# Differential-attention mixer: when VectorE mixes the two maps, splits weights and takes roots

### What is the reference?

```python
def diff_attention_mixer(h, mem, w_in, lq1, lk1, lq2, lk2, subln_g, mem_norm_g, w_mem_kv, w_out, lam_init):
    B, S, _ = h.shape
    proj = h @ w_in
    q, k, v, qm = jnp.split(proj, [DA_WIDTH, 2 * DA_WIDTH, 3 * DA_WIDTH], axis=-1)
...
    o = diff_attention(q, k, v, lam, lam_init, subln_g).astype(h.dtype)
    om = memory_attention(qm, mem, mem_norm_g, w_mem_kv).astype(h.dtype)
    return jnp.concatenate([o, om], axis=-1) @ w_out

# in diff_attention, for each block of 128 queries:
        s = jnp.einsum('bqhmd,bkhmd->bhmqk', q_blk, k).astype(F32) * scale + bias[None, :, None]
        p = jax.nn.softmax(s, axis=-1)
        a = (p[:, :, 0] - lam * p[:, :, 1]).astype(v.dtype)
        return jnp.einsum('bhqk,bkhe->bqhe', a, v)
# and over all of it:
    o = rms_norm(o, subln_g) * (1.0 - lam_init)
```

### Which lines change?

VectorE's loop now does, in step s, the maxima of unit s, the mixing of unit s-1 and then the split of the weight piece. Before, it did the maxima of unit s, the split, and the mixing of unit s. TensorE's scores of unit s now wait for the copy of the scores of a two-map unit before it, in place of its exponentials. The root of each pair's mean squares is made on VectorE by shifts, integer arithmetic and three refining steps, in place of a square root on ScalarE and a reciprocal on VectorE. ScalarE takes one square root of an unused value at the end of its loop. The function for the root was in the second block and is moved up with a width of its own; its callers there pass their width.

```diff
--- before.py
+++ after.py
@@ -367,6 +367,17 @@
         vec.wait_ge(rooted.sem, rooted.at(1))
         vec.reciprocal(ssq, ssq).then_inc(inverted.sem, inverted.one())
 
+    def inverse_root_vector(x, width):
+
+        bits, y, z = STI[:, 8:8 + width].bitcast(I32), STI[:, 12:12 + width], stat(width)
+        chained(vec.tensor_scalar(bits, x.bitcast(I32), 1, None, ALU.arith_shift_right))
+        chained(vec.tensor_scalar(y.bitcast(I32), bits, -1, 0x5f3759df, ALU.mult, ALU.add))
+        y = y.bitcast(F32)
+        for k in range(3):
+            chained(vec.scalar_tensor_tensor(z, y, -0.5, y, ALU.mult, ALU.mult))
+            chained(vec.tensor_tensor(z, z, x, ALU.mult))
+            chained(vec.scalar_tensor_tensor(y if k < 2 else x, z, 1.5, y, ALU.add, ALU.mult))
+
     DIAG = GC[:, 0, :].rearrange("p (t n) -> p t n", t=TT)
 
     def keep_busy(n, count, ops):
@@ -636,7 +647,8 @@
             maps, h = UNITS[s]
             pe.wait_ge(evac.sem, evac.at({2: (2, 2, 6, 6, 9, 9)[h], 1: 4}[maps]))
             if s:
-                pe.wait_ge(exped.sem, exped.at(groups[s]))
+                read = maxed if UNITS[s - 1][0] == 2 else exped
+                pe.wait_ge(read.sem, read.at(groups[s]))
             for m in range(maps):
                 for q, w, c in segments(s):
                     if maps == 2:
@@ -802,10 +814,6 @@
             n = sum(w for _, w, _ in segments(s))
             act.copy(pt[s % 2][:, 0:n], bank(2)[:, 0:n]).then_inc(p_copied_a.sem, p_copied_a.one())
 
-        def root_scalar(i):
-            act.wait_ge(averaged.sem, averaged.at(i + 1))
-            act.activation(ssqs[i], ssqs[i], ACT.Sqrt).then_inc(rooted.sem, rooted.one())
-
         def turned_pair(j):
             return bank(TURNED[j]).rearrange("p (k t) -> p k t", k=2)
 
@@ -846,13 +854,11 @@
                     W.scalar_high(splits[AHEAD[s]])
                 if s in HALVES and HALVES[s][-1] == 1:
                     piece_scalar(HALVES[s][0])
-                if s in (5, 9):
-                    root_scalar((5, 9).index(s))
                 if s == 6:
                     high_scalar(0)
                 if s == 9:
                     high_scalar(1)
-            root_scalar(2)
+            act.activation(idle, idle, ACT.Sqrt).then_inc(step_a.sem, step_a.one())
             high_scalar(2)
             high_scalar(3)
             W.scalar_high(dense_w + 1)
@@ -930,11 +936,10 @@
                     last = vec.tensor_tensor_reduce(XN[:, t, k * P:(k + 1) * P], mine, mine, 1.0, 0.0, ALU.mult, ALU.add,
                                                     ssqs[i][:, 2 * t + k:2 * t + k + 1])
             chained(last)
-            vec.tensor_scalar(ssqs[i], ssqs[i], 1.0 / P, EPS, ALU.mult, ALU.add).then_inc(averaged.sem, averaged.one())
+            chained(vec.tensor_scalar(ssqs[i], ssqs[i], 1.0 / P, EPS, ALU.mult, ALU.add))
 
         def scale_rows_vector(i):
-            vec.wait_ge(rooted.sem, rooted.at(i + 1))
-            chained(vec.reciprocal(ssqs[i], ssqs[i]))
+            inverse_root_vector(ssqs[i], 4)
             for t in range(TT):
                 part = O[:, t, 2 * i * P:(2 * i + 2) * P].rearrange("p (h e) -> p h e", h=2)
                 vec.tensor_tensor(part, part, spread(ssqs[i][:, 2 * t:2 * t + 2], P), ALU.mult).then_inc(rows_v.sem, rows_v.one())
@@ -956,10 +961,10 @@
             for s in range(N + 2):
                 if 1 <= s < N:
                     weights_vector(s)
+                if 1 <= s <= N:
+                    combine_vector(s - 1)
                 if s in AHEAD:
                     W.vector_low(splits[AHEAD[s]])
-                if s < N:
-                    combine_vector(s)
                 if s == 4:
                     squares_vector(0, 2)
                 if s == 5:
...
```

More of the change, by code:

```diff
@@ L2549, in compressed_add_vector @@
             vec.wait_ge(gated.sem, gated.n)
[L2551 to L2560, removed]
         def gating_norm_vector():
@@ L2570, in gating_norm_vector @@
             chained(vec.tensor_scalar(variance, mv2.rearrange("p (t k) -> p t k", t=TT)[:, :, 1], EPS, None, ALU.add))
-            inverse_root_vector(variance)
+            inverse_root_vector(variance, TT)
         def gating_rows_vector(t):
@@ L2594, in gating_vector @@
             chained(vec.tensor_scalar(ssq, ssq, 1.0 / 512, EPS, ALU.mult, ALU.add))
-            inverse_root_vector(ssq)
+            inverse_root_vector(ssq, TT)
             half_rows_vector(ssq)
```

### What does the profiler show before the change?

How to read it: one execution, slowest core, us unless ns; L and a number is a source line. 1 busy time by engine, 2 the same in 40 slices (tenths; PEclk the granted TensorE clock), 3 DMA queues, 4 the chain that set the end, 5 groups by cost and what they waited for, 6 DMA issues and landing times.

```text
span 2440.9 us, 33155 instructions
## 1 busy us (share of the span) xinstructions
PE 2312.1 (95%) x13436; PEld 2015.0 (83%) x13437; DVE 1781.1 (73%) x2261; ACT 1321.5 (54%) x1445; POOL 0.2 (0%) x5
## 2 busy tenths in 40 slices
PE   5979999988999999999999999989899999989998
PEld 5868999987888888888888888777799989769997
DVE  2255555774889898989898989864588874568885
ACT  3353334543776777777777777744443344444333
POOL 0000000000000000000000000000000000000000
PEclk9989999998999999999999999999899999989999
DMA  4422554322999999999998999942145544224541
GB/s 184 149 104 104 188 178 155 135 87 94 363 365 346 351 355 359 361 345 360 349 361 347 362 341 357 365 171 103 68 153 188 190 163 147 104 87 152 190 183 77
DMA packets 78816, 551.80 MB, mean 226 GB/s; under 512 B 9834, under 2 KB 10632, under 8 KB 12484
## 3 DMA queue, kind: packets, MB, share of 16 engines
q1 hardware_dynamic: 76062, 541.32, 59.2%
q10 hardware_dynamic: 2598, 8.30, 1.0%
HBM read 548.54 MB, written 1.05 MB: 225 GB/s over the span
## 4 chain that ended last, share of the span: by engine, by line
PE 81%; DVE 8%; ACT 5%; DMA 4%; issue 2%; ACTq 0%; DVEq 0%
PE banks L147 23%; PE banks L149 22%; PE banks L148 22%; DVE weights_low L131 3%; DMA weight_ring<-in_moe_ff 3%; ACT weights_high L121 3%; PE banks L1633 1%; PE banks L627 1%; PE banks L403 1%; PE banks L375 1%; PE banks L2165 1%; PE banks L2196 1%; PE banks L1723 1%; PE banks L1215 1%; DVE hidden_columns_low L447 1%
## 5 line engine op out<-in xcount | busy, mean ns | idle before, releaser
L131 DVE TENSOR_TENSOR weights_low<-weight_ring,weights_high 128x2048 fp32r<-128x2048 f32 x500 | 1142.9, 2290 | 304.6 <-ACT weights_high L121 295.0
L121 ACT CAST weights_high<-weight_ring 128x2048 fp32r<-128x2048 f32 x500 | 953.5, 1908 | 145.6 <-PE banks L149 121.7
L147 PE MATMUL banks<-weights_high,hidden_columns_high 128*128 128x512 f32 (+1 forms) x1560 | 569.2, 365 | 21.1 <-DVE hidden_columns_low L2608 5.9
L149 PE MATMUL banks<-weights_high,hidden_columns_low 128*128 128x512 f32 (+1 forms) x1560 | 555.0, 356 | 0.0
L148 PE MATMUL banks<-weights_low,hidden_columns_high 128*128 128x512 f32 (+1 forms) x1560 | 554.0, 355 | 0.0
L147 PE MATMUL banks<-hidden_columns_high,weights_high 128*128 128x256 f32 x1280 | 365.9, 286 | 10.5 <-DVE statistics L564 8.6
L149 PE MATMUL banks<-hidden_columns_high,weights_low 128*128 128x256 f32 x1280 | 364.7, 285 | 0.0
L148 PE MATMUL banks<-hidden_columns_low,weights_high 128*128 128x256 f32 x1280 | 364.7, 285 | 0.0
L147 PEld LDWEIGHTS banks<-weights_high,hidden_columns_high 128*128 128x128 f32 x1560 | 300.6, 193 | 63.3 <-issue 15.2
L149 PEld LDWEIGHTS banks<-weights_high,hidden_columns_low 128*128 128x128 f32 x1560 | 299.8, 192 | 40.7
L148 PEld LDWEIGHTS banks<-weights_low,hidden_columns_high 128*128 128x128 f32 x1560 | 300.7, 193 | 35.7
(11 more groups left out here) (390 smaller groups left out, 1936.1 us busy)
## 6 DMA issues: line engine op xcount, KB each, us to landing
weight_ring<-in_moe_ff SPq DMA_DIRECT2D x336, 1024.0 KB, 5.6
weight_ring<-in_conv_ff SPq DMA_DIRECT2D x66, 1024.0 KB, 4.8
weight_ring<-in_dense_ff SPq DMA_DIRECT2D x33, 1024.0 KB, 4.8
weight_ring<-in_w_in SPq DMA_DIRECT2D x18, 1024.0 KB, 4.8
weight_ring<-in_b_w_in SPq DMA_DIRECT2D x13, 1024.0 KB, 4.8
weight_ring<-in_a_w_in SPq DMA_DIRECT2D x10, 1024.0 KB, 6.7
weight_ring<-in_cmp_w SPq DMA_DIRECT2D x8, 1024.0 KB, 4.8
weight_ring<-in_w_o SPq DMA_DIRECT2D x8, 1024.0 KB, 4.9
```

Source lines behind the costliest of these rows:

```text
L121: act.copy(self.high[:, s % PARTS, :], self.raw[:, c % RAWS, :]).then_inc(self.high_made.sem, self.high_made.one())
L131: vec.tensor_tensor(self.low[:, s % PARTS, :], self.raw[:, c % RAWS, :], f32(self.high[:, s % PARTS, :]), ALU.subtract).then_inc(self.low_ ...
L147: pe.matmul(to, lh, rh, start=first, stop=False)
L149: return pe.matmul(to, ll, rh, start=False, stop=last)
```

### How long did it take before?

| what | before |
|---|---|
| device time, median of 3 runs | 2439.27 us (2436.83 to 2443.55) |
| the profiled execution's own time | 2442.18 us |
| span of the profiled execution | 2440.9 us |
| TensorE matmuls busy | 2312.1 us (95%) |
| VectorE busy | 1781.1 us (73%) |
| ScalarE busy | 1321.5 us (54%) |
| mean granted clock of TensorE | 0.972 of full speed |
| units of the first mixer, from the first scores to the last sum into the residual | about 92 to 207 us |
| TensorE's wait for exponentials before scores, 60 to 230 us | 0.3 us, once |

### Did it help?

The edit cost 0.53% of the run time.

| what | before | after |
|---|---|---|
| device time, median of 7 runs each | 2443.07 us (2436.83 to 2444.18) | 2455.19 us (2451.24 to 2458.93) |
| ratio, after to before | | 1.0053, 95% interval 1.0040 to 1.0066 |
| span of the profiled execution | 2440.9 us | 2457.6 us |
| from the first scores of the mixer to its first sum into the residual | 112.52 us (92.50 to 205.02) | 126.06 us (92.19 to 218.25) |
| mean granted clock of TensorE, 92 to 207 us | 0.90 | 0.81 |

The kernel became slower by 12.1 us in the medians. In the profiled executions the mixer alone is 13.5 us longer (126.06 - 112.52). The work behind it is the same, and the rest of the two spans differs by some 3 us. Single executions of the changed kernel differ by up to 7.7 us, and the profiled one was its longest.

What follows compares the result with a forecast made beforehand. The first mixer was taken as a chain whose gain or loss reaches the kernel's end whole. Turn and root terms summed to 11.4 us, with perhaps 1 us for clock near 12: 2451 us, range 2443 to 2458.

Steps and rivals of the forecast that it cites:

- The mechanism as foreseen: First mixer: the mixing follows the split, an older finish and the next maxima, so TensorE's turns wait for maxima and mixing.
- The terms of the sum: Added time at the mixer's turns of units 0, 1, 4, 5, 7, 8 and the pair, 11.4 us in sum.
- The clock: TensorE in the mixer: longer pauses are followed by matmuls at the lower clock, perhaps 1 us more.
- The roots: Mixer's pairs: roots removed from ScalarE give back next to nothing; the second vector root costs 0.6 us net, the third is hidden.
- The way to the other side: Mixer: earlier exponentials pull casts and splits ahead, shortening 18.5 us of waits by 8 us, giving 2431 us; faster 0.05.

### Why was the prediction right?

The mixer works through ten units, its heads. For each, TensorE makes scores, VectorE finds the row maxima, ScalarE takes exponentials, VectorE mixes the two maps of a unit into one (the mixing), and TensorE turns the map, right behind the next unit's scores. The split is VectorE's work on a weight piece, behind ScalarE's cast of it, and the finish is VectorE's scaling of a unit's values. The pair is the second pair of heads, whose rows TensorE turns once VectorE has taken their root and scaled them.

**The main cause.** Putting the mixing of a two-map unit behind the next unit's scores and maxima made the kernel slower. In the old kernel with nothing else changed, this order gave 2452.9 us against 2441.6, ratio 1.0043 (1.0029 to 1.0057). It lengthened the mixer by 12.1 of the 13.5 us that the whole change cost. With the mixing put back and all else of the change kept the kernel took 2443.2 us, ratio 1.0002 (0.9992 to 1.0011). The whole change is at 1.0053 (1.0040 to 1.0066).

**The mechanism as foreseen.** The prediction said that the split still came ahead of the mixing of the same unit, that a finish and the next maxima now came in between, and that TensorE, which turns a map right behind the next unit's scores, would wait for both. TensorE's wait for mixed maps rose from 12.2 us in four waits to 20.2 us in six. Units 1 and 8, which had been turned without a wait, now waited 1.91 us each, behind 0.69 us of maxima and the four operations of the mixing. Most telling is VectorE itself ahead of unit 1's mixing: its exponentials were done, and VectorE was idle for 3.89 us, because the maxima in front of the mixing needed scores that TensorE began only in the last 1.2 us of that time.

**The terms of the sum.** Predicted for units 0, 1, 4, 5, 7, 8 and the pair: 1.1, 2.0, 2.7, 1.3, 1.7, 2.0 and 0.6 us, 11.4 us in all. TensorE's timelines give, in stretches from turn to turn, 1.1, 1.4, 4.1, 1.1, 2.8, 2.3 and 0.6 us, and 0.2 us behind them. The waits alone grew by 1.91 us for unit 1, 2.58 for unit 4, 1.72 for unit 7 and 1.91 for unit 8, each within 0.15 us of its term; the 4.1 us also hold the slower matmuls behind unit 1. Two terms fit the stretch but not the wait. Unit 0's wait grew by 1.50 us, where 1.1 was forecast. Unit 5's wait shrank by 1.57 us, from 3.99 to 2.42, where 1.3 us more was forecast: its stretch grew by 1.1 us all the same, because the matmuls ahead of the wait ran 2.56 us longer.

**The clock was sized too small.** The prediction gave it about 1 us. Over the whole mixer TensorE was busy 94.66 us in place of 89.53 with the same matmuls, 5.1 us more, at a mean granted clock of 0.82 in place of 0.89. Of these 5.1 us, 2.56 us lie behind unit 4's turn, where the clock fell from 1.00 to 0.50, and most of that was absorbed. The chain over ScalarE and VectorE came last there, and unit 5's wait shrank instead. With discarded matmuls in the waits, which kept that stretch at 1.00, the way to the next turn was still 10.01 us, against 10.36. Some 2.6 us are left, most of them in two stretches. In the stretch behind unit 1's turn the granted clock fell from 1.00 to 0.78 and the same work took 7.66 us in place of 6.15. Behind unit 5's turn it fell from 0.64 to 0.50, 5.82 us in place of 4.76. Against that, behind unit 0's turn, where both kernels ran slowly for a while, the new one was 0.55 us quicker (8.27 against 8.82 us). With discarded matmuls in all the long pauses, the changed kernel took 2447.0 us, and its mixer was 8.0 us shorter. Part of that is due to pauses that the old kernel had too. The Trainium skill, page "TensorE: Matmul & The Clock Gate", section "Loop structure matters more than you think", gives as a good pattern a loop whose matmuls stay back to back while VectorE copies results out, with the next matmuls following immediately. The old kernel's stretch behind unit 1's turn, which followed without a wait, ran at 1.00, and the trace agrees. In the changed kernel the turn waits for VectorE, which is not that pattern: the 1.91 us wait was followed by matmuls at 1.2 GHz.

**How near the number is.** The forecast was 12 us more, the medians differ by 12.1 us, and the mixer in the two profiled executions by 13.5. That the medians hit 12.1 is closer than the working deserves, since executions of one kernel spread over more than 7 us, and the changed kernel's profiled execution was its longest. Against the 13.5 us the terms of the turns were near, and the clock was the term that was too small.

**The roots.** The prediction said that the removed roots on ScalarE gave nothing back and that the vector root cost 0.6 us net ahead of the pair's turn. Measured from unit 8's turn to the pair's it is 0.62 us against the kernel before (8.10 against 7.48). In the old order the vector root made this stretch 1.97 us longer (9.45 us). The new order with the root left on ScalarE made it 1.01 us shorter (6.47 us): ScalarE's copy of the turned map, which the cast and the split stand behind, began 0.94 us after the turn in place of 1.75, because the next unit's exponentials were already done when the turn came. ScalarE's two loads of its function table around the first root (1.28 us each, at 145.06 and 146.57 us) are gone, and ScalarE then stood idle for 6.00 us there, waiting for maxima; in the old kernel it had waited for them too, 2.35 us behind the second load. The Trainium skill, page "ScalarE: Activation LUTs", section "What ACT_TABLE_LOAD costs", gives 1283 ns for such a load, and the trace agrees; the further 1380 ns of drain that it gives do not show, since the square root began 1.29 us behind the start of its load. What the loads took was off the path.

**The way to the other side** was that earlier exponentials would pull casts and splits ahead enough to win 8 us. Exponentials did start earlier where TensorE had waited before: counted from the first scores, unit 1's at 12.04 us against 13.16. But the cast stands behind the copy of the turned map, which waits for the mixing, and that copy began at 14.68 us against 14.92 (here too counted from the first scores). Of 1.1 us, 0.2 came through.

**What the mixing needed** was shown by placing it behind the maxima of its own unit and ahead of that step's split, with everything else of the change kept: 2432.5 us, ratio to before 0.9964 (0.9951 to 0.9977), and 1.9 us of waiting for mixed maps in place of 20.2. The old kernel's 12.2 us came mainly from the split in front of the mixing, not from the exponentials.

### What carries over to other kernels?

VectorE worked its list in order in every trace here, so an operation came as late as the latest input of anything in front of it. Before moving one behind another, ask what the other waits for and whether it is ready: here a mixing whose inputs were ready went behind maxima whose scores TensorE makes right before it turns the mixed map. Look instead for idle time in front of an operation that waits for something else (2.95 to 3.65 us ahead of seven of the eight splits in the changed kernel's loop), and put the ready work there. When several short waits are added to a chain with matmuls, count the lower clock behind them too, but only where TensorE, and not the chain beside it, comes last.

### What did the runs show of the hardware?

Behind a wait of 1.91 us between matmuls the mean granted clock of the following 7.66 us was 0.78; matmuls of 128x256 there started 0.21 us apart at first, and 0.12 us apart in the old kernel, whose clock was 1.00. With discarded 512-column matmuls in that wait (seven of them) and in the other long ones, the same stretch had a granted clock of 1.00; what that wait does by itself was not run. Eleven dependent operations on 128x4 elements took VectorE 2.2 us (151.02 to 153.19 us), 0.2 us each, though the data are four columns.
